# One-hot rows in the middle of a pick and between gathered rows; the last eight column sets on VectorE

## The chip, the cores and the metric

The kernel runs on one core of a Trainium2 chip. The metric is the device time of one execution in microseconds; the time before is the median of three runs, 4396.49 us (4389.89 to 4403.50). One further execution was profiled, and all rows below are from it.

## The reference

It is one layer of a hybrid trunk (mLSTM, chunked MLP and windowed attention, merged by sigmoid gates), for 128 prompt tokens and 1024 latent tokens, that is nine tiles of 128 tokens. Behind the mixer stands a channel mixer with product keys ("PEER"), and the change lies in the work for it:

```python
q = (xt @ w_q).reshape(T, PEER_HEADS, 2, PEER_DK // 2)
s = jnp.einsum('thpd,hpkd->thpk', q, keys)
v1, i1 = lax.top_k(s[:, :, 0], 16); v2, i2 = lax.top_k(s[:, :, 1], 16)
cand = v1[..., :, None] + v2[..., None, :]            # 256 candidates
vs, ic = lax.top_k(cand.reshape(T, 8, 256), 16)
e1 = take(i1, ic // 16); e2 = take(i2, ic % 16)
ids = e1 * 128 + e2; gw = softmax(vs)
act = gelu(einsum('tkd,td->tk', u_tab[ids], x))       # 128 rows of each table a token
y = einsum('tk,tkd->td', gw * act, v_tab[ids])
```

Each token picks 16 of 16,384 experts in each of 8 heads, weighs the picks by a softmax, and sums rows of two tables of 16,384 x 1024.

## The kernel before

All data are float32. Up to some 1240 us the kernel projects, runs the mLSTM and the attention of the first group. The function `tail` (L1440) holds the rest. Five of the nine tiles (`GATHER`, L1447: 0, 5, 6, 7, 8) fetch the rows of their picks by indirect DMAs of 512 KB, issued by GpSimd (L1807) into a ring of eight, later ten buffers; VectorE makes a dot product of each row of the first table (`dot`, L2356) and adds each row of the second (`add_row`, L2364). The other four tiles (`DENSE`, 1 to 4) take no rows. For them a matrix G of gates, 16,384 experts by 512 tokens, is written to DRAM, and a last stage runs over both tables from end to end: 128 steps with 16 matmul instructions for the activations (L2063), a GELU, a product with G on GpSimd, and 16 instructions for the output (L2079).

**Slots.** Ahead of that last stage stand 144 weight units, for three groups of three tiles: 24 "merge" units (branch projections and gates), 8 "out" units and 16 "query" units a group, with three merge units of the next group ahead of the query units. Unit s is a slot: each engine's program is a loop over s, written out, and the order inside a slot is fixed by hand. Other work is laid into the slots by lists: `pick_slot` (in which slot a head of a tile is picked), `dots_in` (how many gathered rows VectorE takes in a slot), `share_slot` (the softmax of a dense tile) and `batches`.

**Picks.** A pick on VectorE (`pick`, L2397) has three parts: `halves_of` (the best 16 of each half of the scores, and the 256 candidates), `best_of` (the best 16 of these) and `places_of` (their experts). It first waits for the head's scores to come back from DRAM (`first_pick`, L2388), for which SyncE issues the load two slots ahead.

**Batches.** G is made by TensorE, as a product of one-hot matrices. A batch is four tokens; 128 batches (numbers 0 to 127) cover the four dense tiles. For a batch VectorE makes the one-hot rows of e1 for the four tokens in one instruction (`hot_rows`, L2433, 128x512). ScalarE makes the weighted one-hot columns of e2 in eight (`hot_cols`: four Abs, L2168, four Relu, L2173, each 128x128). TensorE multiplies them (`gates`, L2027, eight instructions in the trace) and ScalarE copies the result out (`gate_rows`, L2186) and stores it. The one-hot buffers and the PSUM banks are double: `hot_rows` and `hot_cols` of batch n wait until TensorE has done batch n-2, and `gates` of n waits for the copy of n-2.

The batches of slot s are made in slot s by VectorE and ScalarE, and TensorE multiplies them at the head of slot s+1, ahead of unit s+1. There are two in a merge slot, one in an out slot and one or two by turns in a query slot, from slot 66 to slot 143; slots 144 and 145 hold the last four with no unit beside them:

```python
for s in range(NU + 3):
    for n in batches.get(s - 1, []):
        gates(n)
```

Order of VectorE inside a slot, before (L2476 to L2513): the attention's part (first 24 slots), `share`, the pick, `weights_of` (slot 129: the weights of tile 0, for which a GELU of ScalarE is awaited), the gathered rows of the slot, the `hot_rows` of the slot's batches, and last the unit's own work: in a merge slot `product` (waits for TensorE to finish the unit), behind the last out unit the residual and norm of the group (`add_mixed`, `mean_square`, `modulated`). TensorE may not begin the second matmul of merge unit n before the product of unit n-2, and an out unit waits for the products too. Slots 66 to 71, 88 to 110 (some of them) and 128 to 142 (the even ones) hold picks; slots 72 to 79, 81 to 87, odd ones from 89 to 97, 103, 107, 111 to 118 and odd ones from 131 to 143 hold gathered rows, 142 in all.

Of the kernel before, what the change touches and what calls it, by code (L numbers as in the profile page):

```python
# [1439 lines left out]
def tail(nc, T, keep):  # L1440
# [17 lines left out]
    NBATCH = ND * NB  # L1458
    R = 8
# [51 lines left out]
    with nc.cleanup_on_exit(), ExitStack() as ctx:  # L1511
# [337 lines left out]
        def _(pe):  # L1849
# [167 lines left out]
            def gates(n):  # L2017

                pe.wait_ge(a_done, n + 1)
                pe.wait_ge(b_done, n + 1)  # L2020
                if n >= 2:
                    pe.wait_ge(g_out, n - 1)
                for i, c in turn_at.items():
                    if n == c:
                        pe.wait_ge(pk_out, i + 1)
                for u in range(HB):
                    mm = nc.tensor.matmul(ps[:, 6 + n % 2, u * P:(u + 1) * P], hot[:, n % 2, 1, u, :], hot[:, n % 2, 0, u, :], start=True, stop=True)  # L2027
                mm.then_inc(gm_done, 1)
# [71 lines left out]
        def _(act):  # L2100
# [115 lines left out]
            for s in range(NU + 2):  # L2216
# [14 lines left out]
                for n in batches.get(s, []):  # L2231
                    if n >= 2:
                        gate_rows(n - 2)
                    hot_cols(n)
# [53 lines left out]
        def _(dve):  # L2288
# [108 lines left out]
            def pick(number, shifted, ids=None, keep_e12=None):  # L2397
                first_pick(number)
                picker.best_of(dve, pick_step, number, shifted)
                picker.places_of(dve, pick_step, number, ids, picked, keep_e12)  # L2400

            def pick_dense(number, i, h):
# [3 lines left out]
                pick(number, exd[i % 2][:, at], keep_e12=e12[i % 2][:, :, at])  # L2406
# [3 lines left out]
            def pick_gather(number, gi, h):  # L2410
                at = slice(half_of(gi) + h * TOPK, half_of(gi) + (h + 1) * TOPK)
                pick(number, keep.ex[:, at], ids=keep.ids[:, at])
# [13 lines left out]
            def hot_rows(n):  # L2426
# [3 lines left out]
                if n >= 2:  # L2430
                    dve.wait_ge(gm_done, n - 1)
                first = pickt[i % 2][:, 0, HB * b:HB * (b + 1)]
# [43 lines left out]
            for s in range(NU):  # L2476
# [7 lines left out]
                if s in share_slot:  # L2484
                    share(share_slot[s])
                for number, slot in enumerate(pick_slot):
                    if slot == s:
                        t, h = pick_tile[number], number % PH
                        if t in DENSE:
                            pick_dense(number, DENSE.index(t), h)  # L2490
                        else:
                            pick_gather(number, GATHER.index(t), h)
                if s == weights_slot:
                    weights_of(0)
                for n in range(dots_before[s], dots_before[s + 1]):
                    if n < PICKS:
                        dot(n)
                    else:
                        add_row(n)
                for n in batches.get(s, []):  # L2500
                    hot_rows(n)
                kind, g, j = units[s]
# [149 lines left out]
```

## Time and profile before

| | us |
|---|---|
| median of 3 runs | 4396.49 |
| profiled execution, its own time | 4409.33 |
| its span, first to last instruction | 4407.7 |
| TensorE busy | 3987.0 (90%) |
| VectorE busy | 2952.2 (67%) |
| GpSimd busy | 1527.8 (35%) |
| ScalarE busy | 1060.5 (24%) |
| L2433, the one-hot rows, 128 | 85.0 |

```profile
PE   6999998799999988789886899999999999999993
...
DVE  0111126733334987679576799999999989987788
ACT  0111113334411155567564011111111111111110
...
PEclk8999998679999999799997999999999999999997
DMA  8111125522246349557567999999999999999996
```

Each digit is the busy share of one fortieth of the span (110 us), in tenths; PEclk is TensorE's granted clock, in tenths of 2.4 GHz. The slots with batches run from about 1550 us to 2358 us, which is from digit 14 to digit 21, counted from 0. From the end of digit 21 on is the last stage.

### The profile page before, as it was taken

What the parts mean: (1) busy time and instruction counts of PE and PEld (TensorE: products, weight loads), DVE (VectorE), ACT (ScalarE), POOL (GpSimd) and SP (SyncE); (2) the same over time, 40 slices, a digit from 0 to 9 for tenths busy, and PEclk for the clock granted to TensorE, in tenths of its full rate; (3) what the DMA queues carried; (4) which work ended last, traced back from release to release, by engine and by line L of the source; (5) the groups of instructions that cost most, each with busy time, mean ns of one, the idle gap of its engine ahead of it and who ended that gap; (6) DMA issues with size and microseconds to landing.
All of it is one profiled execution on the core that took longest, in us unless ns stands there. A gap on an engine that the chain in (4) does not pass through costs nothing.

```text
span 4407.7 us, 41727 instructions
## 1 busy us (share of the span) xinstructions
PE 3987.0 (90%) x12950; PEld 2150.0 (49%) x12950; DVE 2952.2 (67%) x6584; ACT 1060.5 (24%) x2380; POOL 1527.8 (35%) x1524
## 2 busy tenths in 40 slices
PE   6999998799999988789886899999999999999993
PEld 1444446666655555556553444444444444444441
DVE  0111126733334987679576799999999989987788
ACT  0111113334411155567564011111111111111110
POOL 0000000100000014104214666666665666566563
PEclk8999998679999999799997999999999999999997
DMA  8111125522246349557567999999999999999996
GB/s 306 67 53 49 54 94 155 175 65 75 61 158 188 113 179 356 188 163 274 220 211 285 384 393 400 389 384 401 401 390 372 385 385 385 370 392 398 361 394 231
DMA packets 558252, 1134.97 MB, mean 257 GB/s; under 512 B 44364, under 2 KB 305996, under 8 KB 552928
## 3 DMA queue, kind: packets, MB, share of 16 engines
q0 software_dynamic: 187312, 680.61, 40.0%
q1 hardware_dynamic: 355768, 408.99, 27.5%
q10 hardware_dynamic: 14976, 43.00, 2.5%
q8 instruction: 93, 1.52, 0.1%
q14 instruction: 103, 0.84, 0.1%
HBM read 1048.12 MB, written 84.33 MB: 257 GB/s over the span
## 4 chain that ended last, share of the span: by engine, by line
PE 43%; DVE 19%; DMA 8%; issue 5%; ACT 2%; POOL 2%; SPq 0%; DVEq 0%; ACTq 0%; POOLq 0%
PE tl_ps L2063 12%; PE tl_ps L2079 11%; DVE tl_ps L2364 7%; PE tl_ps L1906 5%; DMA big<-in_peer_u 4%; PE tl_ps L1976 4%; PE tl_ps L1924 2%; DVE late L2356 2%; PE tl_ps L1949 2%; DMA late<-in_peer_u,ids 2%; PE tl_ps L2027 2%; PE tl_ps L2055 2%; POOL late L1807 1%; DMA s_sc<-tl_route_or_g 1%; PE tl_ps L1880 1%
## 5 line engine op out<-in xcount | busy, mean ns | idle before, releaser
L2079 PE MATMUL tl_ps<-big 128*128 128x512 f32 x2048 | 909.8, 598 | 22.7 <-POOL big L1819 16.6
L2063 PE MATMUL tl_ps<-big 128*128 128x512 f32 x2048 | 908.9, 597 | 0.0
L1807 POOL DMA_INDIRECT late<-in_peer_u,ids x538 | 551.9, 1026 | 875.8 <-DVE late L2356 701.6
L1807 POOL DMA_INDIRECT late<-in_peer_v,ids x516 | 512.4, 993 | 442.8 <-DVE tl_ps L2364 222.4
L2079 PEld LDWEIGHTS tl_ps<-big 128*128 128x128 f32 x2048 | 382.9, 192 | 461.2 <-issue 443.0
L2063 PEld LDWEIGHTS tl_ps<-big 128*128 128x128 f32 x2048 | 382.9, 192 | 434.6 <-issue 434.6
L2364 DVE SCALAR_TENSOR_TENSOR tl_ps<-late,big,tl_ps 128x1024 f32<-128x1024 f32 x410 | 527.8, 1287 | 36.9 <-DVE tl_ps L2364 0.9
L2356 DVE SCALAR_TENSOR_TENSOR late<-late,tl_ps 128x1024 f32<-128x1024 f32 x410 | 478.6, 1216 | 6.3 <-DMA late<-in_peer_u,ids 5.2
L1906 PE MATMUL tl_ps<-big 128*128 128x384 f32 x1152 | 398.6, 497 | 6.9 <-ACT tl_route_or_g L2142 4.6
L2263 ACT COPY big<-tl_ps 128x512 f32<-128x512 f32 x256 | 149.4, 584 | 902.7 <-PE tl_ps L2055 902.7
L387 PE MATMUL pj_ps_z<-big,late 128*128 128x512 f32 (+1 forms) x864 | 351.6, 567 | 8.8 <-DMA big<-in_w_in 8.1
L1906 PEld LDWEIGHTS tl_ps<-big 128*128 128x128 f32 x1152 | 217.1, 194 | 156.5 <-issue 28.8
L2277 ACT ACTIVATE big<-tl_ps 128x512 f32<-128x512 f32 x128 | 76.4, 597 | 806.9 <-PE tl_ps L2063 806.9
L1976 PE MATMUL tl_ps<-big 128*128 128x384 f32 x768 | 267.5, 506 | 1.4 <-ACT big L2119 1.4
L387 PEld LDWEIGHTS pj_ps_z<-big,late 128*128 128x128 f32 x864 | 165.2, 192 | 191.6 <-issue 173.9
L2027 PE MATMUL tl_ps<-tl_hot_or_fin 128*128 128x128 f32 x1024 | 154.3, 307 | 100.0 <-DVE tl_hot_or_fin L2433 57.0
L2055 PEld LDWEIGHTS tl_ps<-ident,big 128*128 128x128 f32 x1024 | 128.8, 143 | 199.4 <-issue 129.3
L2055 PE MATMUL tl_ps<-ident,big 128*128 128x128 f32 x1024 | 157.0, 277 | 64.5 <-DMA big<-in_peer_u 61.2
L2173 ACT ACTIVATE tl_hot_or_fin<-tl_hot_or_fin,big 128x128 f32<-128x128 f32 x512 | 210.9, 482 | 4.3
L2027 PEld LDWEIGHTS tl_ps<-tl_hot_or_fin 128*128 128x128 f32 x1024 | 143.0, 217 | 133.5 <-DVE tl_hot_or_fin L2433 79.4
L1924 PE MATMUL tl_ps<-big 128*128 128x384 f32 x576 | 201.1, 493 | 7.7 <-DVE big L2300 4.2
L2447 DVE TENSOR_TENSOR late<-late,tl_ps 128x1024 f32<-128x1024 f32 x124 | 150.9, 1217 | 84.9 <-PE tl_ps L2079 84.7
(335 smaller groups left out, 4721.8 us busy)
## 6 DMA issues: line engine op xcount, KB each, us to landing
big<-in_peer_u SPq DMA_DIRECT2D x128, 512.0 KB, 7.3
big<-in_peer_v SPq DMA_DIRECT2D x128, 512.0 KB, 9.2
big<-in_w_merge SPq DMA_DIRECT2D x72, 512.0 KB, 4.0
s_g<-late ACTq DMA_DIRECT2D x32, 1024.0 KB, 6.3
tl_route_or_g<-s_g SPq DMA_DIRECT2D x32, 1024.0 KB, 27.4
big<-in_w_peer_q SPq DMA_DIRECT2D x48, 512.0 KB, 5.3
big<-in_w_branch SPq DMA_DIRECT2D x72, 256.0 KB, 4.3
late<-in_w_ada SPq DMA_DIRECT2D x8, 2048.0 KB, 7.8
```

Source lines behind the costliest of these rows:

```text
L387: mm = nc.tensor.matmul(ps_z[j % 3][:, 0:n], ht[:, k, :], weights(k, c0, n), start=(k == 0), stop=(k == DC - 1))
L1807: nc.gpsimd.indirect_dma_start(ring[slot_of[n]], None, table[0], bass.IndirectOffsetOnAxis(ap=keep.ids[:, at:at + 1], axis=0)).then_inc(ro ...
L1906: mm = nc.tensor.matmul(ps[:, j % 2, 0:GN].rearrange("p (i n) -> p i n", i=GT), wring[:, s % W, k * P:(k + 1) * P], states[:, :, k, :], st ...
L1924: mm = nc.tensor.matmul(ps[:, 2 + j % 2, 0:GN].rearrange("p (i n) -> p i n", i=GT), wring[:, s % W, D + k * P:D + (k + 1) * P], states[:, ...
L1976: mm = nc.tensor.matmul(ps[:, 4 + j % 2, 0:GN], wring[:, s % W, k * P:(k + 1) * P], merged[:, k, :], start=(k == 0), stop=(k == DC - 1))
L2027: mm = nc.tensor.matmul(ps[:, 6 + n % 2, u * P:(u + 1) * P], hot[:, n % 2, 1, u, :], hot[:, n % 2, 0, u, :], start=True, stop=True)
L2055: tr = nc.tensor.transpose(ps_t[:, a * P:(a + 1) * P], ut_in[:, s % 2, (4 * b + a) * P:(4 * b + a + 1) * P], ident[:])
L2063: mm = nc.tensor.matmul(ps_a, utt[:, s % 2, k, :], h2t[:, k, :], start=(k == 0), stop=(k == DC - 1))
L2079: mm = nc.tensor.matmul(ps_o[v % 2][:, b, :], w[:, slot, i * P:(i + 1) * P], vch[:, slot, b * 512:(b + 1) * 512], start=(c == 0), stop=(c ...
L2173: a = nc.scalar.activation(hot[:, n % 2, 1, u, :], hot[:, n % 2, 1, u, :], ACT.Relu, bias=pickt[i % 2][:, 2, t:t + 1], scale=minus[i % 2][ ...
L2356: nc.vector.scalar_tensor_tensor(out=ring[slot_of[n]], in0=ring[slot_of[n]], scalar=1.0, in1=ps_row if gi else h2g[:], op0=ALU.mult, op1=A ...
L2364: nc.vector.scalar_tensor_tensor(out=into, in0=ring[slot_of[n]], scalar=wts[:, k:k + 1], in1=into, op0=ALU.mult, op1=ALU.add).then_inc(use ...
```

## The change

```diff
+    NCOL = NBATCH - 8
 ...
             def gates(n):
                 pe.wait_ge(a_done, n + 1)
-                pe.wait_ge(b_done, n + 1)
+                if n < NCOL:
+                    pe.wait_ge(b_done, n + 1)
 ...
                     if n >= 2:
                         gate_rows(n - 2)
-                    hot_cols(n)
+                    if n < NCOL:
+                        hot_cols(n)
 ...
-            def pick(number, shifted, ids=None, keep_e12=None):
+            def pick(number, shifted, between, ids=None, keep_e12=None):
                 first_pick(number)
+                if between:
+                    hot_rows(between[0])
                 picker.best_of(dve, pick_step, number, shifted)
+                for n in between[1:]:
+                    hot_rows(n)
                 picker.places_of(dve, pick_step, number, ids, picked, keep_e12)
 ...
                 dve.wait_ge(pk_out, i + 1)
                 if n >= 2:
                     dve.wait_ge(gm_done, n - 1)
+                if n >= NCOL:
+                    for u in range(HB):
+                        t = HB * b + u
+                        nc.vector.tensor_scalar(hot[:, n % 2, 1, u, :], keep.iota[:], pickt[i % 2][:, 1, t:t + 1], pickt[i % 2][:, 2, t:t + 1],
+                                                ALU.is_equal, ALU.mult)
 ...
+                hots = batches.get(s, [])
                 for number, slot in enumerate(pick_slot):
                     if slot == s:
 ...
-                            pick_dense(number, DENSE.index(t), h)
+                            pick_dense(number, DENSE.index(t), h, hots)
                         else:
-                            pick_gather(number, GATHER.index(t), h)
+                            pick_gather(number, GATHER.index(t), h, hots)
+                        hots = []
+                if hots:
+                    hot_rows(hots[0])
                 if s == weights_slot:
                     weights_of(0)
-                for n in range(dots_before[s], dots_before[s + 1]):
-                    if n < PICKS:
-                        dot(n)
-                    else:
-                        add_row(n)
-                for n in batches.get(s, []):
+                half_way = (dots_before[s] + dots_before[s + 1]) // 2
+                for n in range(dots_before[s], half_way):
+                    dot(n) if n < PICKS else add_row(n)
+                for n in hots[1:]:
                     hot_rows(n)
+                for n in range(half_way, dots_before[s + 1]):
+                    dot(n) if n < PICKS else add_row(n)
```

In a slot with a pick the rows of the slot's first batch are now made between `halves_of` and `best_of`, and those of the second between `best_of` and `places_of`. In a slot without one, the first batch comes ahead of `weights_of` and the gathered rows, and the second between the two halves of the gathered rows. For batches 120 to 127 (slots 141 to 145) ScalarE makes no columns; VectorE makes them, by four 128x128 instructions ahead of the row instruction of the batch. The number of row instructions, and all else, stays.

## Rows read from the trace of the kernel before

**Rows 1.** Windows: stretch, its length, busy time by engine, granted clock, DMA share, GB/s
```profile
1550.00:2362.00 812.00, 685.73 (x2713) 445.84 (x2711) 578.36 (x1861) 497.17 (x1294) 200.19 (x153) 0.92 0.65 225
...
1620.00:1697.00 77.00, 61.92 (x199) 33.05 (x198) 58.02 (x96) 38.11 (x96) 36.25 (x31) 0.93 1.01 368
...
2342.00:2362.00 20.00, 10.48 (x43) 8.72 (x42) 11.05 (x11) 15.62 (x40) 5.13 (x5) 0.59 0.41 148
...
3000.00:4000.00 1000.00, 972.36 (x2630) 454.70 (x2629) 918.62 (x1680) 114.96 (x204) 625.29 (x646) 0.99 1.01 386
```

**Rows 2.** TensorE's waits, 1550 to 2362 us: total, times, longest (us)
```profile
PE tl_ps L2027 <- DVE tl_hot_or_fin L2433: 57.0, 25, 8.7
PE tl_ps L2027 <- ACT tl_hot_or_fin L2173: 27.1, 7, 5.1
```

**Rows 3.** Timeline of VectorE, slot 67: start, duration, instruction, count
```profile
1564.13 0.29 DVE L1308 MAX8 tl_pk_v<-tl_heads 128x8 f32<-128x128 f32 x1
...
1567.70 0.42 DVE L1308 MAX8 tl_pk_vs<-tl_pk_cand 128x8 f32<-128x256 f32 x1
...
1570.31 0.17 DVE L1359 TENSOR_SCALAR tl_pk_part<-tl_pk_ic 128x16 uint32<-128x16 uint32 x1
...
1573.10 1.29 DVE L2433 TENSOR_TENSOR tl_hot_or_fin<-iota,big 128x512 f32<-128x512 f32 x2
...
1575.81 0.29 DVE L1308 MAX8 tl_pk_v<-tl_heads 128x8 f32<-128x128 f32 x1
```

**Rows 4.** Timeline of TensorE, heads of merge units 107 and 108
```profile
1992.79 5.33 PE L1906 MATMUL tl_ps<-big 128*128 128x384 f32 x16
...
2002.32 5.33 PE L1906 MATMUL tl_ps<-big 128*128 128x384 f32 x16
```

**Rows 5.** Timeline of TensorE and VectorE, slots 79 to 81; brackets: idle before, releaser
```profile
1679.42 0.70 DVE L2321 TENSOR_TENSOR tl_ps<-tl_ps,big 128x512 f32<-128x512 f32 x1 [5.01 <-PE tl_ps L1949]
...
1696.08 3.78 PE L2027 MATMUL tl_ps<-tl_hot_or_fin 128*128 128x128 f32 x16 [7.11 <-DVE tl_hot_or_fin L2433]
```

**Rows 6.** Timeline of VectorE and TensorE, slots 88, 89 and 94
```profile
1773.87 0.06 DVE L1342 MEMSET tl_pk_hold<- 128x1 f32 x1 [19.61 <-DMA tl_heads<-s_sc]
...
1783.59 2.07 PE L2027 MATMUL tl_ps<-tl_hot_or_fin 128*128 128x128 f32 x8 [8.71 <-DVE tl_hot_or_fin L2433]
...
1832.15 0.29 DVE L1308 MAX8 tl_pk_v<-tl_heads 128x8 f32<-128x128 f32 x1 [5.90 <-issue]
```

**Rows 7.** TensorE's waits, 1904 to 2128 us
```profile
PE tl_ps L2027 <- DVE tl_hot_or_fin L2433: 15.2, 11, 2.4
```

**Rows 8.** Timeline of GpSimd and VectorE, slots 111 to 119
```profile
2036.59 1.68 POOL L1807 DMA_INDIRECT late<-in_peer_u,ids  x1 [35.07 <-DVE late L2356]
...
2104.18 1.21 POOL L1807 DMA_INDIRECT late<-in_peer_u,ids  x1 [0.30 <-issue]
...
2126.88 0.56 DVE L2302 TENSOR_TENSOR tl_gate<-tl_gate,tl_ps 128x384 f32<-128x384 f32 x1 [7.05 <-PE tl_ps L1924]
```

**Rows 9.** TensorE's waits, 2205 to 2342 us
```profile
PE tl_ps L2027 <- DVE tl_hot_or_fin L2433: 9.0, 3, 4.9
```

**Rows 10.** Timeline of TensorE, slot 130: batches 101 and 102
```profile
2216.17 3.47 PE L2027 MATMUL tl_ps<-tl_hot_or_fin 128*128 128x128 f32 x16 [4.85 <-DVE tl_hot_or_fin L2433]
```

**Rows 11.** Timeline of TensorE and VectorE, batches 122 to 127 and last stage's first transpose
```profile
2340.38 1.95 PE L2027 MATMUL tl_ps<-tl_hot_or_fin 128*128 128x128 f32 x16
...
2345.91 2.05 PE L2027 MATMUL tl_ps<-tl_hot_or_fin 128*128 128x128 f32 x8 [3.58 <-ACT tl_hot_or_fin L2173]
...
2358.29 1.06 PE L2055 MATMUL tl_ps<-ident,big 128*128 128x128 f32 x4
...
2341.54 0.69 DVE L2433 TENSOR_TENSOR tl_hot_or_fin<-iota,big 128x512 f32<-128x512 f32 x1 [10.91 <-PE tl_ps L2027]
```

**Rows 12.** Groups by line and shape, VectorE: busy, mean ns of one
```profile
L2356 DVE SCALAR_TENSOR_TENSOR late<-late,tl_h2g 128x1024 f32<-128x1024 f32 x128 | 152.5, 1223 | 27.3 <-DMA late<-in_peer_u,ids 26.8
...
L2377 DVE TENSOR_TENSOR big<-big 128x128 f32<-128x128 f32 x1 | 0.3, 293 | 8.4 <-ACT big L2253 8.4
```

More of the change, by code:

```diff
@@ L2395, in first_pick, with pick_dense @@
                 picker.halves_of(dve, pick_step, number, [heads[:, b, a, :] for a in range(2)])
-            def pick(number, shifted, ids=None, keep_e12=None):
+            def pick(number, shifted, between, ids=None, keep_e12=None):
                 first_pick(number)
+                if between:
+                    hot_rows(between[0])
                 picker.best_of(dve, pick_step, number, shifted)
+                for n in between[1:]:
+                    hot_rows(n)
                 picker.places_of(dve, pick_step, number, ids, picked, keep_e12)
-            def pick_dense(number, i, h):
+            def pick_dense(number, i, h, between):
                 at = slice(h * TOPK, (h + 1) * TOPK)
@@ L2405, in pick_dense, with pick_gather @@
                     dve.wait_ge(pk_t, i - 1)
-                pick(number, exd[i % 2][:, at], keep_e12=e12[i % 2][:, :, at])
+                pick(number, exd[i % 2][:, at], between, keep_e12=e12[i % 2][:, :, at])
                 if h == PH - 1:
                     nc.vector.memset(hold[:, 0:1], 0.0).then_inc(exd_in, 1)
-            def pick_gather(number, gi, h):
+            def pick_gather(number, gi, h, between):
                 at = slice(half_of(gi) + h * TOPK, half_of(gi) + (h + 1) * TOPK)
-                pick(number, keep.ex[:, at], ids=keep.ids[:, at])
+                pick(number, keep.ex[:, at], between, ids=keep.ids[:, at])
                 if h == PH - 1:
```

## The prediction

> **What bounds the kernel now.** I read the page's forty slices first, then the windows of the trace. From 3000 to 4000 us the DMA engines are busy all the time (share 1.01, 386 GB/s) beside TensorE at 972 of 1000 us [rows 1]. What the last stage moves is fixed: both tables once, G, and the gathered rows left over after slot 143 (1280 less 142). So the last stage has a length of its own, and it begins when batch 127 is multiplied: TensorE's first transpose stands directly behind it, at 2358.29 us [rows 11]. The change touches nothing behind that point. What it can win lies between 1550 and 2358 us, and I count what comes off there one to one from the end.
>
> In that stretch no single engine is full: TensorE is busy 686 of 812 us, VectorE 578, ScalarE 497, and the DMAs have a share of 0.65 [rows 1]. The view of waits says what TensorE's gaps are. It waits 57.0 us in 25 pieces for one-hot rows of VectorE and 27.1 us in 7 for columns of ScalarE, in both at the same instruction, the gate product [rows 2]. Each piece needs its own look at the timeline: what would be late next if the rows came sooner?
>
> **The change, by stretches.** I name the edit that moves rows forward the order edit, and the other the column edit.
>
> The order edit adds no instruction. A pick runs from 1564.13 to 1573.10, where the rows follow; `best_of` begins at 1567.70 and `places_of` at 1570.31 [rows 3]. So a slot's first rows come 5.4 us sooner (1573.10 - 1567.70) and, in a slot with two batches, the second set 2.8 us (1573.10 against 1570.31; two sets take 1.29 us, and the first of them now lies ahead of both). The pick itself ends when it did.
>
> (a) Slots 66 to 80. With a pick VectorE needs 11.7 us a merge slot (1564.13 to 1575.81 [rows 3]), TensorE 9.53 (1992.79 to 2002.32 [rows 4]), so in the pick slots VectorE is the bound; making its rows sooner gives TensorE a head start of some 3 us once, not in each slot. In the out slots behind, TensorE waits because VectorE takes the gathered rows first and these come late from the DMA, which is full here (share 1.01 [rows 1]); now the one set of rows stands ahead of them, and TensorE runs on. But all of VectorE's rows stand ahead of the residual of group 1, which TensorE awaits in the end with 7.11 us in slot 81, and there nothing is reordered. The head start is therefore worth what VectorE waited for TensorE before the residual: 5.01 us [rows 5]. Bounds: 0 (weights fetched sooner could push gathered rows back by as much) and 5.01. I take 5.0, since the rows' own order on the queue is unchanged.
>
> (b) Slot 88. VectorE waits 19.61 us for the scores of tile 3, then picks, and TensorE waits 8.71 us for the rows behind the pick [rows 6]. They now stand behind `halves_of`: 5.4 us sooner. ScalarE comes next, since from here to slot 98 it makes each pair's columns behind a store of scores that it has waited for (its share of the 27.1 us in [rows 2] lies mostly here). That chain starts from TensorE's units, so it shifts along. Bounds: 1.5 (if one wait for columns of the mean length, 27.1 / 7 = 3.9, came in its place) and 8.7 (the whole wait). I take 5.4.
>
> (c) Slots 99 to 119. Eleven waits for rows, 15.2 us [rows 7]. Following slot by slot with 9.53 us for TensorE, 11.3 to 11.7 for a VectorE slot with a pick and some 8.5 to 9.5 for one with gathered rows (5 or 6 of at most 1.22 us [rows 12], two sets, the product), TensorE is 3 us ahead of before at slot 104, some 6 at slot 107 and 7 at slot 111, because each run of picks is followed by a slot in which VectorE catches up and a second set of rows no longer stands at a slot's end. From 111 to 118 VectorE takes 47 rows, and 39 of them are issued by GpSimd between 2036.59 and 2104.18, nearly without a gap, 1.73 us each [rows 8]. This supply starts 3 us sooner and so bounds what can be won there; it leaves room because VectorE stood 7.05 us before the product of slot 119 [rows 8]: 3 + 7.05 is 10. Bounds: 4 (the first run of picks alone) and 15.2. I take 10.
>
> (d) Slots 128 to 141. Three waits, 9.0 us [rows 9]. The longest, 4.85 us [rows 10], is for batches 101 and 102 behind `weights_of`; one of the two comes forward, the other stays behind, so 1.6 us go (half a pair's product and one set). Of the other two, 4.2 us together, ScalarE's columns would be next for about 1.3. I take 4.5; bounds 1.6 and 9.0.
>
> (e) The last four batches. From 2340.38 + 1.95 = 2342.3 to 2358.29 TensorE does four products in 16.0 us [rows 11], at a granted clock of 0.59 over that stretch [rows 1], thus mostly at the lower of the two levels (1.2 GHz), where one batch takes 2.05 us. In between, it waits for ScalarE: copy and eight instructions a batch. The column edit puts four VectorE instructions of 128x128 in their place. No such instruction stands in the trace; the nearest is a TENSOR_TENSOR of that shape, 0.29 us [rows 12]. Four cost 0.8 us if they overlap as the picks' instructions do, 1.2 if not, and at least 0.4 (an instruction of 16 columns takes 0.17 [rows 3], and two may overlap by more than half). I take 0.8; with the rows, 1.45 us a batch. VectorE can begin batch 124 at 2341.5 as before [rows 11]; TensorE multiplies 124 from 2343.1 and the pair after pair dependence (n waits for n-2) makes one round of two batches 2 x 2.05 or 1.45 + 2.05 + a hand-over of 0.3: four batches end at about 2349.8. Win 8.5. Bounds: 5 (1.2 us and 2.05, all in a chain) and 10.5 (1.05 us a batch, the full clock).
>
> On this price the Trainium skill has a rule in "VectorE: DVE Perf Modes", section "The TRN2 errata — SBUF-src ops pay a fixed extra latency per instruction": a fixed cost comes with every small instruction, which speaks against four short ones a batch. By its table four of 128 elements come to 0.5 to 0.8 us as an estimate, and the sum below would be at most 1 us better.
>
> The column edit's other half, batches 120 to 123, lies in slots 141 to 143. VectorE gets 3.2 us of work there and has 10.91 us of waiting behind it [rows 11], so it costs nothing; without that cover it would cost those 3.2. ScalarE is freed of about 12 us, which I count as nothing since TensorE has no wait for columns there.
>
> New waits: `hot_rows` waits for the product two batches back, and now stands in front of `best_of` and of gathered rows. In the query slots VectorE runs ahead of TensorE, so it will wait there with rows and picks queued behind it, and GpSimd's next gathers behind those rows. The cover is VectorE's wait for the next head's scores, as 5.90 us in slot 94 [rows 6], and 19.61 in slot 88. I count 0.
>
> **Sum.** 5.0 + 5.4 + 10 + 4.5 + 8.5 = 33.4 us. The profiled execution took 4409.33 us (span 4407.7), so it would be 4376. It stands 12.8 us above the median of the runs, 4396.49; I apply the difference to the median: 4363 us. The ends of the terms add up to 12.1 and 48.4; they are hardly all low or all high at once, so this case has 24 to 43 us, 4353 to 4372.
>
> **Rivals.**
> A. Part of it is given back (13 to 24 us, 4378). Stretch (a) gives nothing, since the DMAs are full there, and in (c) the supply of rows by GpSimd starts no sooner: 0 + 4 + 4 + 2 + 8 = 18. For it: share 1.01, and gaps of 0.3 us between gathers. Against: the wait of 7.05 us behind them.
> B. No change (4396). The edits do what they say, but the last stage does not move with its start: its pace is the DMA's, and if its first steps find weights and rows no sooner, nothing stays. Against: its first loads, too, are released by TensorE's transposes at 2358.29, and the DMA share just before is 0.41 [rows 1].
> C. Slower. In the twelve pairs of query slots that have a pick and gathered rows (five from 88 on, seven from 128 on) `hot_rows` holds VectorE up in mid-slot. The longest hold seen is 10.91 us [rows 11], the cover 5.90; if every pair lost the 5.0 between, and picks came late by it, that is +60 against -33.4: 4423. It decides only where a hold is longer than the wait for scores behind it. Against: VectorE's wait for scores follows TensorE's units, so both shift alike.
> D. More than the forecast. All 57 us of waits for rows go, with the lower clock behind the longer ones (2.07 us for 8 instructions at 1783.59, of which 16 take 1.95 at 2340.38 [rows 6, 11]), and (e) in full: over 50 us, 4340.
>
> **How the numbers follow.** Forecast 0.67, A 0.17, B 0.06, C 0.03, D 0.07. About 0.3%, 13 us, is what a measurement of this kernel can tell from no change. Faster by more: forecast, D and nearly all of A, 0.90; within: B and a little of A, 0.07; slower: 0.03. The range takes in A's middle and reaches towards D, and the runs themselves lie 14 us apart: 4345 to 4385.
>
> **What would show it.** The waits of TensorE for L2433 between slot 66 and 143 fall from 57 us to about 25, of which 7 before slot 81's products, 3 in slot 89 and 3 in slot 130. VectorE's wait before the residual in slot 79 (5.01) goes to nothing or near: that is (a). The distance from batch 123's product to the first L2055 falls from 16.0 to some 7.5 us, and no L2168 stands behind batch 119. The first L2055 stands at about 2325, and from there to the end it is 2049 us as before. I would be wrong if that distance grew, if VectorE's waits for L2027 in the query slots exceeded what goes from its waits for scores, or if the waits for rows turned into waits for columns (L2173 well above 27 us).

## The result, and the profile after

The changed kernel takes 4381.84 us (median of 11 runs, 4374.67 to 4385.97); the kernel before took 4402.31 us beside it (11 runs). The ratio is 0.9957, with a 95% interval of 0.9947 to 0.9968: 19 us faster (the medians lie 20.5 us apart). Two later sets of runs gave 0.9963 and 0.9951. The forecast was 33.4 us: the direction is right and the range (4345 to 4385) holds the time, but the gain is little more than half of what was forecast, and 14.7 us if it is counted from the 4396.49 that the forecast started from. Of the 18.8 us between 4363 and 4381.8, 5.8 are the kernel before, which was itself that much slower beside these runs than in the three runs shown ahead; 13 are the forecast.

The profiled execution took 4379.11 us (span 4377.5). Busy times from its page:

```profile
PE 3971.2 (91%) x12950; PEld 2142.1 (49%) x12950; DVE 2958.2 (68%) x6616; ACT 1038.8 (24%) x2316; POOL 1533.4 (35%) x1524
```

The lines moved a little: gate product L2029, one-hot rows L2445, new columns L2442, ScalarE's columns L2170 and L2175, dots L2359, `add_row` L2367, gathers L1808, the product with G L1820, the last stage's first transposes L2057, its matmuls L2065 and L2081.

**What answers to [rows 2].** The group of the gate product, from 1550 us to the first L2057; behind the second bar stands the idle time before it and what ended it:

```profile
L2029 PE MATMUL tl_ps<-tl_hot_or_fin 128*128 128x128 f32 x1024 | 146.1, 293 | 71.9 <-DVE tl_hot_or_fin L2445 40.6 <-issue 19.6 <-ACT tl_hot_or_fin L2175 11.5
```

The waits for rows fell from 57.0 to 40.6 us and not to 25; those for columns from 27.1 to 11.5; what is put down to "issue" rose from 15.9 to 19.6. The three long waits that were to stay did stay, in TensorE's timeline, ahead of slots 81, 89 and 130:

```profile
1689.85 3.70 PE L2029 MATMUL tl_ps<-tl_hot_or_fin 128*128 128x128 f32 x16 [7.11 <-DVE tl_hot_or_fin L2445]
...
1771.88 2.08 PE L2029 MATMUL tl_ps<-tl_hot_or_fin 128*128 128x128 f32 x8 [3.92 <-DVE tl_hot_or_fin L2445]
...
2185.79 2.07 PE L2029 MATMUL tl_ps<-tl_hot_or_fin 128*128 128x128 f32 x8 [3.96 <-DVE tl_hot_or_fin L2445]
...
2309.05 2.95 PE L2029 MATMUL tl_ps<-tl_hot_or_fin 128*128 128x128 f32 x16
...
2318.71 0.60 PE L2057 MATMUL tl_ps<-ident,big 128*128 128x128 f32 x4
```

The last two lines answer to [rows 11]: from the pair of batches 122 and 123 to the first transpose it is 9.66 us (2309.05 to 2318.71), where it was 17.91. VectorE now sets the pace there, with no gap:

```profile
2315.96 1.10 DVE L2442 TENSOR_SCALAR tl_hot_or_fin<-iota,big 128x128 f32<-128x128 f32 x4
2316.98 0.68 DVE L2445 TENSOR_TENSOR tl_hot_or_fin<-iota,big 128x512 f32<-128x512 f32 x1
2317.59 8.22 DVE L2367 SCALAR_TENSOR_TENSOR tl_acc<-late,big,tl_acc 128x1024 f32<-128x1024 f32 x6
```

A batch takes 1.63 us (2315.96 to 2317.59): 1.02 for the columns, 0.61 for the rows. Four column instructions are thus 1.0 us and not 0.8.

So the last stage starts at 2318.71 us, 39.6 us sooner than in the trace before, more than the 33.4 of the sum. But it then takes 2058.8 us (to 4377.5) where it took 2049.4. One place shows most of it. These are windows of ten microseconds of the trace after (stretch, length, busy time by engine, granted clock, DMA share, GB/s), from 110 us behind the first transpose on:

```profile
2428.71:2438.71 10.00, 3.15 (x7) 1.92 (x8) 9.27 (x8) 0.59 (x1) 7.19 (x6) 0.60 1.03 403
...
2448.71:2458.71 10.00, 10.00 (x27) 4.58 (x27) 5.37 (x5) 0.59 (x1) 3.04 (x3) 1.00 0.33 112
```

and at the same distance in the trace before:

```profile
2488.29:2498.29 10.00, 10.00 (x31) 4.87 (x30) 7.02 (x7) 1.08 (x2) 8.31 (x8) 1.00 1.02 408
```

In a stage that the DMAs bound, their share falls to 0.33 for ten microseconds, from 130 us behind the first transpose, the same as 6.7 us without a transfer. I call this the hole, and "share" below is the DMA share in this window. The length that the stage has gained stands ahead of the first tile's finish on VectorE: from the first transpose to it, it is 209.3 us before and 218.6 after, and behind it 1840 us in both. What leads to it stands in the timelines after, TensorE's first:

```profile
2435.56 1.12 PE L2057 MATMUL tl_ps<-ident,big 128*128 128x128 f32 x4 [8.29 <-DMA big<-in_peer_u]
2436.47 9.21 PE L2065 MATMUL tl_ps<-big 128*128 128x512 f32 x16
```

and GpSimd's:

```profile
2319.13 1.93 POOL L1808 DMA_INDIRECT late<-in_peer_v,ids  x1 [13.48 <-DVE tl_acc L2367]
...
2446.39 1.27 POOL L1820 TENSOR_TENSOR big<-big,tl_route_or_g 128x512 f32<-128x512 f32 x1 [4.75 <-ACT big L2280]
2448.07 0.98 POOL L1808 DMA_INDIRECT late<-in_peer_v,ids  x1 [0.41 <-issue]
2455.71 1.93 POOL L1808 DMA_INDIRECT late<-in_peer_v,ids  x1 [6.66 <-DVE tl_acc L2367]
```

TensorE waits for a slice of the first table a third time (8.29 us; in the first 200 us of the stage there were two such waits before, now three). Its matmuls come late and in part at the lower clock (granted clock 0.76 over these 9.21 us for 16, where 7.03 us is usual), the seventh product with G waits 4.75 us for its activation, and the gathers stand behind it in GpSimd's queue. Rows stop coming, VectorE frees no buffers, and 6.66 us more go by.

The held product is not enough for a hole, though. In the trace before, the fifth product waits longer, and so do the gathers behind it (GpSimd's timeline), while the DMA share of that stretch is 1.04 and 1.06:

```profile
2447.48 1.27 POOL L1819 TENSOR_TENSOR big<-big,tl_route_or_g 128x512 f32<-128x512 f32 x1 [5.98 <-ACT big L2277]
2448.90 0.98 POOL L1807 DMA_INDIRECT tl_gate<-in_peer_v,ids  x1
2456.90 1.93 POOL L1807 DMA_INDIRECT tl_hot_or_fin<-in_peer_v,ids  x1 [7.02 <-DVE tl_acc L2364]
```

```profile
2448.29:2458.29 10.00, 10.00 (x28) 4.64 (x27) 3.87 (x4) 0.59 (x1) 2.83 (x3) 1.00 1.04 396
2458.29:2468.29 10.00, 10.00 (x28) 4.64 (x27) 7.53 (x6) 1.08 (x2) 8.16 (x8) 1.00 1.06 382
```

There the loads of the tables fill the gap that the gathers leave (their queue has 0.53 of the DMAs' time in the second window, and 0.13 in the hole), and the slice that TensorE needs next lands in 18.4 us. In the changed kernel the fifth product waits for nothing and the gathers pause for less (1.36 and 5.47 us, for VectorE); the same load takes 29.7 us beside them, and TensorE's third wait follows.

Before, the first gathers and the first transpose stood the other way round:

```profile
2354.11 1.93 POOL L1807 DMA_INDIRECT late<-in_peer_v,ids  x1 [23.53 <-DVE tl_acc L2364]
```

They began 4.2 us ahead of the first transpose (2358.29); now they begin 0.4 us behind it (2319.13 against 2318.71). VectorE used to finish its last rows early and wait out ScalarE's columns with gathered rows; with the columns on VectorE the gathered rows come last. So the gathers moved 35.0 us, TensorE 39.6.

### The profile page after: what moved, and what is told of

Read it like the earlier page. It is cut to its first block, busy times and chain, and to the rows that moved or that the text cites. A ratio compares the mean times of both kernels' runs of the same rounds, so it can differ in the third digit from the quotient of the medians.

```text
span 4377.5 us, 41689 instructions
## 1 busy us (share of the span) xinstructions
PE 3971.2 (91%) x12950; PEld 2142.1 (49%) x12950; DVE 2958.2 (68%) x6616; ACT 1038.8 (24%) x2316; POOL 1533.4 (35%) x1524
## 4 chain that ended last, share of the span: by engine, by line
PE 40%; DVE 21%; DMA 8%; issue 5%; ACT 2%; POOL 2%; SPq 0%; DVEq 0%; ACTq 0%; POOLq 0%
PE tl_ps L2065 11%; PE tl_ps L2081 10%; DVE tl_ps L2367 9%; DMA big<-in_peer_u 5%; PE tl_ps L1907 5%; PE tl_ps L1977 4%; DVE late L2359 3%; PE tl_ps L1925 2%; PE tl_ps L1950 2%; DMA late<-in_peer_u,ids 1%; PE tl_ps L2057 1%; POOL late L1808 1%; PE tl_ps L2029 1%; PE tl_ps L1881 1%; DMA s_sc<-tl_route_or_g 1%
## 5 line engine op out<-in xcount | busy, mean ns | idle before, releaser
L2081 PE MATMUL tl_ps<-big 128*128 128x512 f32 x2048 | 907.8, 597 | 23.2 <-POOL big L1820 17.1
L2065 PE MATMUL tl_ps<-big 128*128 128x512 f32 x2048 | 910.6, 598 | 0.0
L1808 POOL DMA_INDIRECT late<-in_peer_u,ids x538 | 556.6, 1035 | 847.8 <-DVE late L2359 675.9
L1808 POOL DMA_INDIRECT late<-in_peer_v,ids x516 | 512.2, 993 | 448.0 <-DVE tl_ps L2367 223.0
L2081 PEld LDWEIGHTS tl_ps<-big 128*128 128x128 f32 x2048 | 382.1, 192 | 460.6 <-issue 441.8
L2065 PEld LDWEIGHTS tl_ps<-big 128*128 128x128 f32 x2048 | 383.5, 192 | 435.7 <-issue 435.7
L2367 DVE SCALAR_TENSOR_TENSOR tl_ps<-late,big,tl_ps 128x1024 f32<-128x1024 f32 x410 | 527.8, 1287 | 36.5 <-issue 0.3
L2359 DVE SCALAR_TENSOR_TENSOR late<-late,tl_ps 128x1024 f32<-128x1024 f32 x410 | 478.1, 1216 | 6.5 <-DMA late<-in_peer_u,ids 5.6
L1907 PEld LDWEIGHTS tl_ps<-big 128*128 128x128 f32 x1152 | 216.9, 194 | 157.3 <-issue 29.5
L2057 PEld LDWEIGHTS tl_ps<-ident,big 128*128 128x128 f32 x1024 | 128.1, 142 | 210.4 <-issue 128.6
L2057 PE MATMUL tl_ps<-ident,big 128*128 128x128 f32 x1024 | 156.4, 276 | 75.3 <-DMA big<-in_peer_u 71.6
L2029 PE MATMUL tl_ps<-tl_hot_or_fin 128*128 128x128 f32 x1024 | 146.1, 293 | 71.9 <-DVE tl_hot_or_fin L2445 40.6
L2175 ACT ACTIVATE tl_hot_or_fin<-tl_hot_or_fin,big 128x128 f32<-128x128 f32 x480 | 197.8, 482 | 4.0
L1977 PEld LDWEIGHTS tl_ps<-big 128*128 128x128 f32 x768 | 148.6, 198 | 98.5 <-issue 9.3
```

The lines of the kernel that those rows point to most:

```text
L1808: nc.gpsimd.indirect_dma_start(ring[slot_of[n]], None, table[0], bass.IndirectOffsetOnAxis(ap=keep.ids[:, at:at + 1], axis=0)).then_inc(ro ...
L1907: mm = nc.tensor.matmul(ps[:, j % 2, 0:GN].rearrange("p (i n) -> p i n", i=GT), wring[:, s % W, k * P:(k + 1) * P], states[:, :, k, :], st ...
L1977: mm = nc.tensor.matmul(ps[:, 4 + j % 2, 0:GN], wring[:, s % W, k * P:(k + 1) * P], merged[:, k, :], start=(k == 0), stop=(k == DC - 1))
L2057: tr = nc.tensor.transpose(ps_t[:, a * P:(a + 1) * P], ut_in[:, s % 2, (4 * b + a) * P:(4 * b + a + 1) * P], ident[:])
L2065: mm = nc.tensor.matmul(ps_a, utt[:, s % 2, k, :], h2t[:, k, :], start=(k == 0), stop=(k == DC - 1))
L2081: mm = nc.tensor.matmul(ps_o[v % 2][:, b, :], w[:, slot, i * P:(i + 1) * P], vch[:, slot, b * 512:(b + 1) * 512], start=(c == 0), stop=(c ...
```

## The experiments

All ratios are to the kernel before, run beside; their 95% intervals stand in brackets.

Theory 1: what the DMAs have left when the gathers start sets the end; the column edit moves the gathers by less than TensorE, and TensorE's lead causes the hole. Rival 2: the stretch ahead of the last stage varies by itself. Rival 3: the last stage does.

**Second profiles of both kernels.** b2 is the kernel before, a2 and a3 the changed one.

> The kernel before once more, for a second profile. Theory 1 (the change gives back some 9 us in the first 220 us of the last stage, as a hole in the DMAs): here the first L2055 stands at about 2358 us, the last stage takes 2049 us within 3, and the DMA share of every 20-us window from 2358 to 2600 us is 0.95 or more. Rival 2 (the stretch ahead of the last stage is itself of varying length): the first L2055 moves by 10 us or more. Rival 3 (the last stage varies from one execution to the next whatever the change): its length moves by 5 us or more, with a hole in the DMAs in this kernel too.

> The changed kernel once more, for a second profile and a closer ratio; ratio 0.9957, 0.994 to 0.997. Theory 1: the first L2057 at about 2319 us (39.6 sooner than in the kernel before), the last stage 2058 us, the third wait for the peer_u load at its start some 8 us, and a 20-us window with a DMA share below 0.8 between 2430 and 2480 us. Rival 2: the first L2057 at 2328 us or later. Rival 3: the last stage at 2049 us, without the hole.

> The changed kernel a third time, beside the two variants with a late start on the same chip. Ratio to before 0.996. Third wait for a slice of the table 8 us, DMA share of about 0.34 in the ten microseconds from 130 us after the first L2057, last stage 2055 to 2062 us.

b2: first L2055 at 2350.89, last stage 2043.6 us, no hole. a2: first L2057 at 2328.61, last stage 2061.6, third wait 8.28 us, share 0.36 at the same place; ratio 0.9963 (0.9951 to 0.9976). a3, once more: 2326.68, 2055.9, third wait, share 0.32; 0.9951 (0.9932 to 0.9969). The hole belongs to the kernel, and rival 3 alone does not explain it. Rival 2 holds in part: the start of the last stage moves by 7 to 10 us between executions of one kernel.

**Each edit alone.**

```diff
-    NCOL = NBATCH - 8
+    NCOL = NBATCH            # o1: order edit alone
```

> The changed kernel with NCOL = NBATCH: the order edit alone. By the sum on record the last stage starts 24.9 us sooner than before (in the trace of after 39.6 - 8.0 = 31.6), so its first transpose stands at 2327 us. Theory 1: only the part that is not given back shows in the time: 4375 to 4390 with the before kernel at 4402, ratio 0.995 to 0.998, and the loss in the last stage depends on the phase in which it starts. Rival 3: ratio 0.993 (31 us).

> The kernel before with the column edit alone (batches 120 to 127). The last stage starts 8.0 to 8.5 us sooner, at 2350 us. Theory 1: 0 to 8 us in the time, ratio 0.998 to 1.000, by the phase in which the last stage starts. Rival 3: 8 us, ratio 0.998.

o1: 4385.86 us, ratio 0.9966 (0.9953 to 0.9979); first transpose at 2330.81, gathers 4.2 us ahead of it, last stage 2048.4 us, no hole (share 1.01). c1 (the kernel before with the column edit): 4397.74 us, ratio 0.9994 (0.9986 to 1.0003); gathers 0.4 us behind the first transpose, third wait 8.13 us, last stage 2055.2, share 0.34. The hole comes with the column edit, in both kernels, and the edit alone is worth nothing that can be measured: 3 us, between 1 lost and 6 won. The order edit alone is worth 15 us by its runs (9 to 21), also less than the 24.9 of the forecast.

**A late start for TensorE.** l1 and l2 are one kernel, l3 has 9 for 4:

```diff
+            pe.wait_ge(used, N0 + 4)
             turn_u(0, 0)
```

> The changed kernel with one more wait: TensorE begins the last stage's transposes only when VectorE has taken the first four gathered rows behind the batches. That puts them some 4.6 us behind the start of the rows' gathers, as it was by itself in the kernel before (first L1807 behind the batches 4.2 us ahead of the first transpose; in the changed kernel 0.4 us behind it). Theory 1 (the end is set by the DMA work that is left when the gathers start; TensorE's start ahead of them is worth nothing, and it costs the hole of some 7 us at 130 us, since the slice loads are awaited a third time and the held weigh holds the gathers): the stage starts 4.6 us later, the third wait and the hole (share 0.34) are gone, and the time is 4 to 8 us below the changed kernel's 4384. Rival (the end follows TensorE's start): 4 to 5 us above it.

> The same kernel as l1, for its ratio against before and against the changed kernel on one chip. Theory 1: 0.9948, that is 5 us or more below the changed kernel of this call; last stage 2044 to 2049 us, no hole. Rival (the first result was luck, the end follows TensorE's start): level with the changed kernel or above it.

> TensorE begins the last stage only behind the ninth gathered row instead of the fourth, some 6.5 us later still (11 us behind its start in the changed kernel). Theory 1 (the gathers' start and the DMA work set the end; TensorE has 17 and 19 us of waiting for slices ahead of it): still within 5 us of l2, though it starts 6.5 us later. Rival (l2 sits at the one right phase and each us of TensorE's start costs one): 6 us or more above l2.

l1: 4369.09 us, 0.9948 (0.9930 to 0.9965). l2: 4373.38 us, 0.9943 (0.9924 to 0.9962), beside a3's 4376.6. One added wait on TensorE, and the time does not rise; by the intervals its fall is not settled either. The traces are sharper. l2's timelines of TensorE and of GpSimd, and its window 130 us behind the first transpose:

```profile
2323.62 1.08 PE L2057 MATMUL tl_ps<-ident,big 128*128 128x128 f32 x4 [4.25 <-issue]
```

```profile
2319.62 1.93 POOL L1808 DMA_INDIRECT late<-in_peer_v,ids  x1 [13.43 <-DVE tl_acc L2368]
...
2448.05 1.27 POOL L1820 TENSOR_TENSOR big<-big,tl_route_or_g 128x512 f32<-128x512 f32 x1
```

```profile
2453.62:2463.62 10.00, 10.00 (x31) 4.81 (x30) 7.13 (x6) 1.29 (x3) 8.30 (x8) 1.00 1.02 390
```

TensorE stands idle for 4.25 us, the gathers are 4.0 us ahead again, the product that waited in the changed kernel does not wait (the fifth does, 6.51 us, as in the kernel before), and there is no hole. From the start of slot 141 to the end it is 2084.0 and 2088.0 us, against 2094.0, 2096.0 and 2090.7 in three profiles of the changed kernel. The rival needed 4 to 5 us more; these traces have 7 to 8 less, and the two groups do not overlap. l3 ended at 4376.19 us, 0.9950 (0.9931 to 0.9970), and 2091.1 us from slot 141: of 6.3 us more delay, 5.1 show in its trace. So by these traces TensorE's start is worth nothing until 4 us behind that of the gathers, and a start later than that costs most of its delay (one trace); theory 1 as written for l3 was too broad.

**The column edit with the late start, without the order edit.**

> The kernel before with the column edit and the late start of l1 (TensorE begins the last stage behind the fourth gathered row); the order edit is left out. Theory 1: the gathers start 5.0 us sooner than in the kernel before, no hole: from the start of slot 141 to the end 2086 us instead of 2091 (before) or 2089 to 2097 (with the column edit and no late start); ratio 0.9985 to 0.999. Rival (the column edit is worth nothing in any case): ratio 1.000, 2091 us.

c2: 4394.59 us, 0.9989 (0.9976 to 1.0002), no hole, 2085.4 us from slot 141. The trace is as theory 1 has it, the ratio fits both.

**Other ways round the hole.** w1 has FIRST_ADD = N0 + 58 for + 50, so that each product with G stands eight gathers later in GpSimd's queue; m1 has four gathered rows in slots 141 and 143, m2 the same with FIRST_ADD = N0 + 46 and the late start.

> The changed kernel with FIRST_ADD eight rows further on: every product of G on GpSimd stands eight gathers later in its queue. Theory 1 (the hole comes from a product that waits for its activation and holds the gathers): no idle wait for L2280 before the seventh product, no hole, 5 to 8 us less than the changed kernel. Rival (the third wait for a slice is what costs, whatever stands in GpSimd's queue): the hole stays or TensorE waits for products instead, 0 us or some us more.

> The changed kernel with four gathered rows in each of slots 141 and 143 instead of two; four rows fewer for the last stage. Theory 1: the DMAs are half idle there, four rows of 512 KB are 5.4 us of the last stage (1.36 us each at 386 GB/s), and VectorE's 6.6 us of waiting before batch 124 covers most of the 4 x 1.22: 3 to 6 us below the changed kernel. Rival: VectorE is the bound from slot 141 to the first transpose, the start comes 4.9 us later, and the end with it: 0 to 5 us above.

> l2 with four rows of slots 141 and 143 instead of two, and FIRST_ADD kept at row 192, so that the order of rows and steps in the last stage stays as it was (in m1 it moved by four rows, and the stage came out at 2065 us). Theory 1: four rows fewer are 5.4 us of DMA work, VectorE's longer way to the first transpose costs 2 to 3: 2 to 5 us below l2. Rival (any other spacing of rows and steps costs holes as in m1 and w1, 15 us behind the first finish): above l2 by 3 or more.

w1: 4382.04 us, 0.9963 (0.9950 to 0.9977). The hole is gone (share 1.03) and the first tile's finish comes 204.7 us behind the first transpose instead of 218.6. But it does not tell the held product from the third wait, for both are gone: TensorE waits 6.24 us for a product 94 us behind the first transpose, and so comes late enough for the slice, though that takes 28.9 us as in the changed kernel. And the stage takes 2062.6 us: what w1 won is lost behind that finish (1857.9 us against 1840), in many windows and not in one place. m1: 4385.59 us, 0.9983 (0.9968 to 0.9998), hole 0.32, stage 2064.8: the hole again, with the spacing of rows and steps shifted by four. m2: 4377.97 us, 0.9956 (0.9941 to 0.9971), stage 2042.9, but not faster than l2: whether four rows moved forward gain anything stays open.

**Halves of the order edit.** p1 keeps it in slots with a pick and has the old order in the others; d1 is l2 with the old order from slot 128 on.

> The changed kernel with the order edit in slots with a pick alone; in slots without one the rows come behind the gathered rows, as before. A stretch's length is its measure: slots 66 to 81, 147.6 us without the order edit and 138.3 with it; 99 to 120, 222.1 and 216.2; 128 to 141, 116.6 and 117.3. If the head start of the picks is what pays, 66 to 81 stays at 142 or less and 99 to 120 at 218; if the rows ahead of the gathered rows pay, 66 to 81 goes back to 145 or more. By the sum on record both halves are needed in 66 to 81.

> l2 with the order of before in the slots from 128 on. Slots 128 to 141: 116.6 us (as in three traces without the order edit), against 115.2 to 120.4 with it; waits for rows 9 to 11 us instead of 4, waits for columns 0 to 3 instead of 3 to 9. By the sum on record it would be 4.5 us longer than with the order edit.

p1: slots 66 to 81 took 143.4 us, between 147.6 and 138.3, 99 to 120 took 218.5; one run, 4401.57 us, beside a median of 4393.21 for the kernel before. What VectorE waited for in slots 66 to 80 tells the halves apart, before, after and in p1 (waits: total, times, longest):

```profile
DVE late L2356 <- DMA late<-in_peer_u,ids: 13.2, 13, 2.3
```

```profile
DVE late L2359 <- DMA late<-in_peer_u,ids: 9.8, 12, 2.4
```

```profile
DVE late L2359 <- DMA late<-in_peer_u,ids: 9.4, 11, 2.0
DVE tl_ps L2324 <- PE tl_ps L1950: 5.1, 1, 5.1
```

The pick half shortens VectorE's waits for gathered rows by some 4 us; the other half takes away the wait before the residual [rows 5], which p1 still has. d1: slots 128 to 141 took 115.8 us, waits for rows 10.8, for columns 3.1; one run, 4377.38 us. With the new order (l2) the stretch took 115.7 us with 4.0 us of waits for rows, so the order edit is worth nothing there.

**More columns on VectorE.** n1 and n3 are l2 with batches 100 to 127 (slots 128 to 145), q1 with 34 to 49 (slots 88 to 98) as well:

```diff
-    NCOL = NBATCH - 8
+    NCOL = NBATCH - 28       # n1, n3; n2 adds m2's rows
```

> l2 with the columns of batches 100 to 127 on VectorE, instead of 120 to 127. Theory 1 (in slots 128 to 141 ScalarE's columns are what TensorE waits for once the rows come sooner): its waits for L2175 there, 3 to 9 us, go, VectorE has room (a pair of slots takes 18 us, its work 16.5), and the stretch comes down from 115 to 120 us to some 112; 3 to 6 us below l2. Rival (VectorE becomes the bound): waits for rows rise by what the waits for columns fall or more, the stretch stays at 117 us or above.

> n1 once more: ratio 0.9907, slots 128 to 141 at 106.5 us within 1, from the first L2058 to the end 2043 to 2049 us without the hole.

> n1 with four gathered rows in slots 141 and 143 instead of two and FIRST_ADD at row 192, as in m2. By the trace of m2 (2082.3 us from the start of slot 141 to the end, against 2086.0 in l1 and l2) 3 to 4 us below n1; if m2's time of 4378 us tells the truth instead, level with n1 or above it.

> n1 with the columns of batches 34 to 49 (slots 88 to 98) on VectorE too, 44 batches in all. Theory 1 (ScalarE, held by the stores of scores ahead of its columns, sets the pace of the query slots): waits for L2176 go there, slots 90 to 99 fall from 103 to 108 us to some 95, and 5 to 9 us come off n1. Rival (those slots wait for the scores' way through DRAM and the picks, so VectorE is late there as soon as ScalarE isn't): waits for rows take their place, the stretch stays above 101 us, and n1's time is kept within 3 us.

n1: 4358.43 us, 0.9907 (0.9886 to 0.9928). n3: 4362.56 us, 0.9917 (0.9904 to 0.9931). Slots 128 to 141 took 106.5 and 106.0 us; n3's last stage took 2053.7 (2096.5 from slot 141; n1 2085.2) though it had no hole at its start. n2: 4362.03 us, 0.9919 (0.9898 to 0.9940), level with n1. TensorE's and ScalarE's waits in slots 128 to 140 of the changed kernel:

```profile
PE tl_ps L2029 <- DVE tl_hot_or_fin L2445: 5.6, 2, 4.0
PE tl_ps L1995 <- ACT tl_route_or_g L2144: 4.7, 5, 1.5
PE tl_ps L2029 <- issue: 4.5, 2, 2.5
PE tl_ps L2029 <- ACT tl_hot_or_fin L2175: 2.8, 1, 2.8
...
ACT tl_route_or_g L2144 <- DMA s_sc<-tl_route_or_g: 21.1, 5, 5.4
```

and of n1:

```profile
PE tl_ps L2029 <- DVE tl_hot_or_fin L2446: 7.6, 5, 3.4
...
ACT tl_route_or_g L2133 <- PE tl_ps L1977: 58.3, 13, 9.7
```

ScalarE now waits for TensorE, 58.3 us, and TensorE for hardly anything but rows. q1: 4347.64 us, 0.9892 (0.9877 to 0.9908), the fastest here, some 28 us below the changed kernel by the ratios; slots 90 to 99 took 83.7 us, where every other kernel took 100.6 to 110.1. The same waits in slots 90 to 98, in l2:

```profile
PE tl_ps L2029 <- ACT tl_hot_or_fin L2176: 10.1, 3, 3.7
PE tl_ps L2029 <- issue: 6.0, 3, 2.2
PE tl_ps L2029 <- DVE tl_hot_or_fin L2446: 2.7, 2, 1.4
...
ACT tl_route_or_g L2145 <- DMA s_sc<-tl_route_or_g: 23.6, 8, 5.4
```

and in q1:

```profile
PE tl_ps L2030 <- DVE tl_hot_or_fin L2447: 7.3, 7, 1.6
PE tl_ps L1996 <- ACT tl_route_or_g L2146: 1.3, 3, 1.0
```

## Why the prediction came out as it did, point by point

All lengths below are from the first matmul of one slot's unit to that of another, out of TensorE's timelines. "Without" is the mean of the profiles without the order edit (before, b2, c1, c2), "with" that of ten with all of it and ScalarE's columns up to batch 119 or 127 (after, a2, a3, o1, l1 to l3, m1, m2, w1).

| slots | without | with | gain | forecast |
|---|---|---|---|---|
| 66 to 81 | 147.6 | 138.7 | 8.9 | (a) 5.0 |
| 88 to 90 | 27.6 | 21.0 | 6.6 | (b) 5.4 |
| 90 to 99 | 103.8 (100.6 to 110.1) | 104.0 (101.8 to 107.1) | 0 | 0 |
| 99 to 120 | 221.8 | 215.2 | 6.6 | (c) 10 |
| 128 to 141 | 117.7 | 117.7 | 0 | (d) 4.5 |
| 65 to 141, all | 765.0 | 743.0 | 22.0 | 24.9 |

| from slot 141 | to the first transpose | to the end |
|---|---|---|
| old columns (before, b2, o1) | 44.2 | 2091.3 |
| column edit (c1, after, a2, a3, p1) | 35.1 | 2093.3 |
| column edit, late start (l1, l2, c2, d1) | 39.4 | 2085.9 |
| forecast (e) | 8.5 less | 8.5 less |

**The step that failed is the one that all others stood on: "the last stage has a length of its own, and it begins when batch 127 is multiplied".** It holds for the order edit, which moves gathers and TensorE together (4.2 us apart in before, b2 and o1). It does not hold for the column edit, where the stage became some 11 us longer (2055.2 to 2061.6 us against 2043.6 to 2049.4). Term (e) had its mechanism right up to the first transpose (9.1 us against 8.5), and the end did not follow: by these means 2.0 us later instead of 8.5 sooner, 10.5 us of the 13 that are missing. The single traces overlap here (2089.1 to 2096.8 us against 2087.7 to 2093.5), so it is certain only that the 8.5 us did not come; c1's runs allow 6 at most. The gathers' start on GpSimd [rows 11 has VectorE's side of it] and not TensorE's transpose had to be carried through. That the order of these two starts matters is shown by the four traces of the last row but one, 2084.1 to 2087.9 us, with n1 and q1 at 2085; n3, with the same late start and no hole, took 2096.5, so it is not all that makes the stage long. How it leads to the hole (the slice that takes 30 us, the third wait, the held product) is read from the timelines and not tested step by step.

**What stays open, and what was luck.** The runs split the shortfall another way than the traces: o1 alone stays 10 us behind its forecast, c1 6 us. o1's own trace has 19.4 of 24.9 us up to slot 141, so some us of its shortfall have no place in any trace, and one profile a kernel, with 7 to 10 us between two of the same kernel, can't give them one. And the sum up to slot 141 came near (22.0 against 24.9) by luck: (a) and (b) gave 5.1 us more than their terms, (c) and (d) 7.9 less.

(a) came out at 8.9, beyond its upper bound of 5.01. VectorE's wait before the residual went to nothing, as written; but that was one half of the gain (5.1 us by p1). The bound was wrong because it left out VectorE's waits for gathered rows, 13.2 us in these slots, which the head start of the picks shortens by 4.

(b) 6.6 against 5.4: right in mechanism, 1.2 too small. The wait in slot 89 fell from 8.71 to 3.92 us; 3 was forecast.

(c) 6.6 against 10. By the rule of the sum, GpSimd's supply of rows was to start 3 us sooner and VectorE's 7.05 us of waiting to be used up. The gathers behind slot 111 began 132.3 us behind the start of slot 99 before and 130.1 us after, 2.2 sooner. VectorE's wait of 7.05 us for the product is gone, and it waits 2.2 us for a gathered row there. On this one pair of traces the stretch fell by 8.8 us; the forecast was sized on the slowest of the four traces without the edit (224.1 us against 220.4 to 221.8).

(d) 0 against 4.5, below its lower bound of 1.6; d1, with the old order there, is no longer. The waits for rows fell as forecast, from 9.0 to 5.6 us (4.0 in most others), and the same time came back at the same instructions as waits for columns, issue and scores. ScalarE stands right behind VectorE there. Its timeline after, two copies of scores that wait for a store:

```profile
2225.99 0.37 ACT L2144 COPY tl_route_or_g<-tl_ps 128x256 f32<-128x256 f32 x1 [4.53 <-DMA s_sc<-tl_route_or_g]
...
2241.69 0.37 ACT L2144 COPY tl_route_or_g<-tl_ps 128x256 f32<-128x256 f32 x1 [2.43 <-DMA s_sc<-tl_route_or_g]
```

Between them ScalarE has no idle piece over 0.46 us: it makes three batches of columns of 2.9 us each, copies and stores, and then waits again. Over the stretch it waits 21.1 us for its own stores (shown above) and 14.5 for TensorE. I had costed ScalarE as next in line for 1.3 us, from its share of TensorE's waits, and had not added up its program. n1 and n3 confirm it: with these columns gone the stretch is 10 us shorter. "ScalarE is freed of about 12 us, which I count as nothing" was right for batches 120 to 123 and pointed away from the place where it counts.

**The base.** The trace that I read took 7 us more up to slot 141 than the mean of four of that code (772.2 us against 765.0), nearly all of it in slots 90 to 99, where nothing was forecast. Taking the distance of 12.8 us to the median off the whole was right for that part.

**The price of the columns.** Four instructions took 1.02 us from the first to the next instruction; 0.8 was taken, within bounds of 0.4 to 1.2. The Trainium skill has in "VectorE: DVE Perf Modes", section "The TRN2 errata — SBUF-src ops pay a fixed extra latency per instruction", a fixed cost for every VectorE instruction that reads SBUF, which weighs most on small ones. The trace agrees that a short instruction is dear (0.26 us for 128 columns, 0.61 for 512); the estimate of 0.5 to 0.8 us for four, worked out from the page's table, was too low, and the measured 1.02 decides. It is still no case against the edit: ScalarE needs 1.28 + 1.65 us for the same columns in eight instructions.

**The rivals.** B ("the last stage does not move with its start") had the right idea for a quarter of the gain; it held of the column edit and not of the order edit. A had the size (13 to 24 us) and the wrong place: stretch (a) gave nearly twice its term. C did not come, but its sign did in slots 128 to 140: VectorE's waits for the gate product rose from 8.5 to 15.7 us, by 7.2, and those ahead of its picks fell from 9.3 to 2.9, by 6.4 only; the stretch grew no longer for it (115.7 us against 116.5), so the sign was too sharp. The signs named would have told: first transpose at 2318.71 against 2325 forecast, and from there 2058.8 us and not 2049.

## What to carry to other kernels

In a stage that the DMAs bound, follow each queue that feeds it to its own first issue, and don't count from the first instruction of the busiest engine alone. Where a queue issues gathers and also waits for compute, a late product holds the gathers; here that cost nothing visible while other loads filled the DMAs (share 1.04) and most of ten microseconds when they didn't (0.33). A small lead of another engine can so cost what it wins; a deliberate wait of 4 us took the hole away. When a wait moves from one engine to another at the same instruction, add up the second engine's whole program for a period, its in-order waits too: in the query slots the gain lay in taking work off ScalarE (n1 0.9907, n3 0.9917, q1 0.9892), not in making VectorE's part sooner.

## What I had not expected of the hardware

The hole comes at nearly the same place in every execution with it: the eighth product of G starts 146.3 to 147.7 us behind the first transpose in after, a2, a3, c1 and p1, and 138.0 in the kernel before. And a slice of 512 KB can take 30 us. This one was issued on SyncE's queue (after, its timeline), the first of the two in the line, and released the matmul of 2435.56:

```profile
2405.82 14.94 SPq L1649 DMA_DIRECT2D big<-in_peer_u  x2
```

The median of these loads over the whole kernel is 7.3 us. The load of the same slice took 28.9 us in w1 and 29.5 in c1, but 18.4, 17.2 and 14.9 in before, o1 and l2, where the gathers paused for 13 to 14 us beside it (5.98 + 7.02 in before) and not for 5 to 7. That the gathers beside it make it so long is argued from this contrast; no run here took them away one by one.
